# Every second transfer of weights issued by GpSimd on its own queue

### Which function is being tuned?

```python
cond = jax.nn.silu(c)
mod = cond @ w_ada[l] + b_ada[l]                 # (2048) @ (2048, 12288)
sh1, sc1, g1, sh2, sc2, g2 = jnp.split(mod, 6, axis=-1)
u = _modulate(x, sh1, sc1)
y = _hybrid_mixer(u, w_in[l], ..., w_out[l])     # w_in (2048, 6160), w_out (2048, 2048)
x = _post_norm(ALPHA * x + g1[:, None, :] * y, ln1_w[l], ln1_b[l])
u = _modulate(x, sh2, sc2)
y = _peer(u, peer_wq[l], peer_subkeys[l], peer_u[l], peer_v[l])
x = _post_norm(ALPHA * x + g2[:, None, :] * y, ln2_w[l], ln2_b[l])
```

### What does the change do?

The body of SyncE's loop becomes a function `load(eng, n)`. SyncE calls it for the loads with even numbers, GpSimd for those with odd numbers, after its four tiny transfers and ahead of its gathers. Slots, waits, semaphores and the order in which TensorE uses the loads stay. There are 84 loads on each queue. Nothing else is edited, so that the lists of PE, DVE and ACT hold the same instructions.

```diff
+        def load(eng, n):
+
+            name, s = LOADS[n], SLOT[n]
+            before = [m for m in range(n) if SLOT[m] == s]
+            if before:
+                await_used(eng, before[-1])
+            elif s >= 8:
+                eng.wait_ge(job_done, JOB["pu7" if s < 12 else "hv1"] + 1)
+            dst = slots[s][:, :, :]
+            eng.dma_start(dst.rearrange("p k c -> p (k c)") if name[0] in ADA else dst, load_src(name)
+                          ).then_inc(slot_in[s], 16)
+
         @block.sync
...
-            for n, name in enumerate(LOADS):
-                s = SLOT[n]
...
-                    await_used(sp, before[-1])
...
+            for n in range(0, len(LOADS), 2):
+                load(sp, n)
...
                pool.dma_start(b_gate[32 * g:32 * g + HEADS, :], b_gate_d[HEADS * g:HEADS * (g + 1), :]
                               ).then_inc(b_gate_in, 16)
+
+            for n in range(1, len(LOADS), 2):
+                load(pool, n)
 
             waited = 0
             last_expert = pool.to_reg(NE - 1)
```

More of the change, by code:

```diff
@@ L429, in _ @@
             sp.dma_start(x_halo[:, :], x_halo_d).then_inc(halo_in, 16)
-            for n, name in enumerate(LOADS):
-                s = SLOT[n]
-                before = [m for m in range(n) if SLOT[m] == s]
-                if before:
-                    await_used(sp, before[-1])
[L436 to L440, removed]
+            for n in range(0, len(LOADS), 2):
+                load(sp, n)
             for i in range(2):
```

### What did one profiled run look like?

The page is one execution under the profiler, slowest core; times in us unless marked ns, Lnnn a source line. Parts: engine busy times, 40 slices in busy tenths (PEclk is TensorE's granted clock), DMA queues, the critical chain, the costliest instruction groups (busy, mean ns, idle before and its releaser), DMA issues.

```text
span 947.5 us, 10181 instructions; the slowest of 8 cores (940.2 to 947.5 us)
## 1 busy us (share of the span) xinstructions
PE 674.0 (71%) x3460; PEld 327.5 (35%) x3460; DVE 310.4 (33%) x613; ACT 209.8 (22%) x419; POOL 202.5 (21%) x167
## 2 busy tenths in 40 slices
PE   0567668899999998998856944533634549998874
PEld 0221014556425653223212312423634316433321
DVE  4101001302231111001122579977889994000003
ACT  0630041210001101012002215888409203000000
POOL 4000000000000000000000125899313382554410
PEclk9985559679887887899887975776757869999998
DMA  8999999999999999999999999999999999999990
GB/s 261 343 306 345 341 338 324 341 339 341 329 342 325 333 335 341 311 333 339 341 328 335 338 338 334 335 337 338 325 336 336 335 331 337 319 337 332 325 304 27
DMA packets 46444, 306.31 MB, mean 323 GB/s; under 512 B 8527, under 2 KB 8527, under 8 KB 9321
## 3 DMA queue, kind: packets, MB, share of 16 engines
q1 hardware_dynamic: 25005, 181.17, 57.1%
q0 software_dynamic: 19712, 121.74, 38.5%
q10 hardware_dynamic: 1676, 2.75, 0.9%
HBM read 325.99 MB, written 0.52 MB: 345 GB/s over the span
## 4 chain that ended last, share of the span: by engine, by line
DMA 35%; PE 32%; DVE 14%; issue 11%; POOL 4%; ACT 1%; SPq 1%; DVEq 1%; ACTq 0%; POOLq 0%
DMA slot<-w_ada 14%; DMA slot<-w_in 8%; DMA gathered<-peer_v,index 7%; PE ps L1149 5%; PE ps L1226 5%; PE ps L1368 4%; DVE gathered L968 4%; PE ps L1205 4%; PE ps L1510 3%; DMA gathered<-peer_u,expert 3%; POOL gathered L502 3%; DMA slot<-w_out 3%; PE ps L1320 2%; PE ps L1208 2%; PE ps L1497 2%
## 5 line engine op out<-in xcount | busy, mean ns | idle before, releaser
L502 POOL DMA_INDIRECT gathered<-peer_u,expert x64 | 115.1, 1798 | 619.9 <-DVEq L959 526.6
L1149 PE MATMUL ps<-slot,cond_pad 128*32 128x512 f32 x704 | 127.4, 841 | 78.5 <-DMA slot<-w_ada 78.5
L968 DVE SCALAR_TENSOR_TENSOR gathered<-gathered,u_twice 128x2048 f32<-128x2048 f32 x64 | 144.8, 2290 | 20.2 <-DMA gathered<-peer_u,expert 13.8
L1510 PE MATMUL ps<-gathered,w_slot 128*64 128x512 f32 x512 | 113.5, 594 | 16.8 <-DMA gathered<-peer_v,index 14.8
L510 POOL DMA_INDIRECT gathered<-peer_v,index x64 | 71.9, 1123 | 73.6 <-PE ps L1510 56.7
L1149 PEld LDWEIGHTS ps<-slot,cond_pad 128*32 128x32 f32 x704 | 21.5, 129 | 158.3 <-issue 157.6
L1510 PEld LDWEIGHTS ps<-gathered,w_slot 128*64 128x64 f32 x512 | 42.2, 137 | 87.1 <-issue 87.1
L646 ACT ACTIVATE hot<-iota,minus_id 128x128 f32<-128x128 f32 x176 | 53.2, 388 | 10.2 <-DVEq L998 7.2
L1105 DVE TENSOR_TENSOR z<-ps,g_row 128x512 f32<-128x512 f32 x2 | 1.4, 682 | 132.2 <-PE ps L1510 132.2
L709 DVE TENSOR_TENSOR mods<-ps,mods 128x512 f32<-128x512 f32 x6 | 4.2, 692 | 123.3 <-PE ps L1149 123.0
L1476 PE MATMUL ps<-hot_e,hot 128*128 128x128 f32 x128 | 19.9, 322 | 29.3 <-ACTq L649 21.3
(11 more groups left out here) (287 smaller groups left out, 750.1 us busy)
## 6 DMA issues: line engine op xcount, KB each, us to landing
slot<-w_ada SPq DMA_DIRECT2D x88, 1024.0 KB, 22.3
slot<-w_in SPq DMA_DIRECT2D x44, 1024.0 KB, 21.2
slot<-w_out SPq DMA_DIRECT2D x16, 1024.0 KB, 25.6
slot<-w_q SPq DMA_DIRECT2D x16, 1024.0 KB, 31.9
gathered<-w_ada POOLq DMA_DIRECT2D x8, 1024.0 KB, 19.0
xn<-x_nat SPq DMA_DIRECT2D x4, 1024.0 KB, 12.4
slot<-w_kt SPq DMA_DIRECT2D x4, 1024.0 KB, 18.7
sk_t<-subkeys ACTq DMA_DIRECT2D x1, 1024.0 KB, 10.9
```

Source lines behind the costliest of these rows:

```text
L502: pool.indirect_dma_start(gathered[s][:, :], None, pu_d[:, :], bass.IndirectOffsetOnAxis(ap=expert[:, j:j + 1], axis=0)).then_inc(gathered ...
L968: dve.scalar_tensor_tensor(gathered[s][:, :], gathered[s][:, :], 1.0, u2_twice[:, :], ALU.mult, ALU.mult, accum_out=dots[:, j:j + 1]).then ...
L1149: mm = pe.matmul(ps[32 * c:32 * c + 32, ADA_BANK, :], cond_pad[:, k, :], w[:, c, :], start=k == 0, stop=k == KD - 1)
L1510: mm = pe.matmul(outs[c], w_slot[:, chunk, :], gathered[s][:, c * CH:(c + 1) * CH], start=j == 0, stop=j == CHUNKS - 1)
```

### How fast was the old version?

| | us |
|---|---|
| median of 3 runs | 947.7 (946.41 to 948.03) |
| profiled execution, device time | 949.03 |
| its span, slowest core (core 1) | 947.5 |
| spans of the 8 cores | 940.2 to 947.5 |
| PE / DVE / ACT / POOL busy | 674.0 / 310.4 / 209.8 / 202.5 |
| moved by DMA | 306.31 MB, mean 323 GB/s |

### What happened to the run time?

The edit hardly moved the run time (+0.34%).

The changed kernel takes 952.06 us in the median of nine runs, the kernel before 947.67 in nine beside them; the ratio is 1.0034, 95% interval [1.0021, 1.0047]. That is 2.0 to 4.5 us slower, so it is slower by more than 0.2%, where no change was forecast. The profiled execution took 949.24 us, 2.8 under its median and only 0.2 over the profiled one before (949.03): the two traces show where time moved, but not the loss of the medians.

The account below looks back on a forecast made before the run. The prediction took DMA bytes by rate to bound the kernel. Its terms, 0 + 0 + 0 + 0, left the median at 947.7 us (949.0 for a profiled execution), with a range of 944.5 to 953 us.

Parts of the forecast that it names:

- What bounds the kernel: Whole kernel: DMA engines hardly rest, so time is bytes by rate; 334 GB/s for weights, 332 for gathers.
- SyncE and GpSimd: Issue lists: SyncE loses 84 issues (28 us), GpSimd gains 84 (0.576 us each, 48 us); 0 on the path, gathers start unchanged.
- The start: First loads beside x and the halo: 0 taken, with one transfer (3.14 us) late as upper bound.
- The landing order: Weights: paired landing makes even loads 3.14 us later, covered by the line; 0 taken, 2.4 us gained to 6.3 lost.
- B: 54 to 60 us, TensorE just back from the transposes: the line is short, a rest of 0.84 us.
- A: 384 to 390 us, first quarter of four chunks: a rest of 1.59 us, with 8.0 us margin covering a 3.14 us delay.
- The rate with two queues at once: Weights, judged from gathers beside last weights (541 to 563 us): 334.4 GB/s in both, so 0; bounds 6.2 us either way.
- GpSimd's queue is slower: Rival over the 520 us of weights: 3.1 to 6.2 us lost, 950.8 to 953.9 us; chance 0.08.
- The other two rivals: At A and B: lists drift apart, 950.8 to 954.0 us, chance 0.14; or rests close, 945.3 us, chance 0.12.

Follow-up runs that it names:

- before_again: The kernel before, unchanged, run once more on one chip beside the changed kernel: ratio 1.0000 [0.9970, 1.0030].
- after_third: The changed kernel run a third time, against the kernel before on the same chip: ratio 1.0009 [0.9991, 1.0027], mean over the cores +1.4 us.
- pairs_one_line: Kernel before, still one queue, but the odd load of each pair issued ahead of the even: ratio 1.0021 [0.9988, 1.0053], mean over the cores +0.4 us.
- by_twos: Changed kernel, but the two lists take turns by two loads instead of one: ratio 1.0097 [1.0062, 1.0133] to the kernel before, mean over the cores +5.3 us.
- stream_two: The 168 loads without computation, every second issued by GpSimd: median 533.23 us, mean over the cores 530.18, against 528.26 with all on SyncE.
- stream_pool: The 168 loads without computation, all issued by GpSimd: mean over the cores 530.40 us, against 528.45 with all on SyncE on that chip.
- the three repeats on other chips: The changed kernel, unedited, run three more times against the kernel before: ratios 1.0024, 1.0009 and 1.0010.
- stream_one: The 168 loads without computation, eight slots, all issued by SyncE, control for the split between two queues: median 531.71 us, mean over the cores 528.26.
- the stream kernels: The whole kernel cut to its 168 loads without computation, differing in which engine issues them: means over the cores from 528.26 to 530.49 us.
- halves_one: Each load cut into two halves, both issued on SyncE's one queue, against the kernel before: ratio 1.0287 [1.0238, 1.0336].

### Why was the prediction wrong?

**What bounds the kernel: right.** The share stays at 0.99 to 1.00, so the time is bytes by rate. That is why a small loss of rate went straight into the time.

**SyncE and GpSimd: right.** GpSimd's 84 issues took 0.527 us, not 0.576, so 44 us in all, and none was on the path. The gathers waited for VectorE and not for GpSimd's loads. Whether the first gather stayed where it was is open: 542.8 against 545.1 us in the first pair of traces, 541.2 against 540.8 in the second.

**The start: right.** Over the first 71 us, three slices of the page, the eight cores average 305.4 GB/s before and 304.9 after: 0.2%, 0.1 us.

**The landing order: right in sum, incomplete in its places.** From rows of all cores, the rests (6 us each, one less the mean share) were at B 0.19 us before and 0.16 after; at A 0.87 and 0.61; near 222 us, the place that was not named, 0.02 and 0.41. Together 0.1 us more, where 0 was taken and -2.4 to +6.3 allowed. These places are not fixed, though: in before_again and after_third A has no rest in either, nor has the place near 222 us more than 0.1 us. That lateness of a single transfer is nearly covered fits pairs_one_line, which lost 0.4 us (0.5); by_twos suggests that two are not.

**The rate with two queues at once: this step failed.** It read 334.4 GB/s in both stretches, "so 0". stream_two measured what it wanted: -0.44% in the rate, 1.9 us; the whole kernel lost 0.3 to 0.4% from 20 to 500 us, which makes 1.6 to 2.1 of 520 us. The row could not have shown it. In the 22 us from 541 the eight cores stray from 330 to 339, a standard deviation of 3.0, so their mean is known to 1.1 GB/s, 0.3%, as much as the effect. And there the second queue carried gathers, not loads. A mean over cores was taken as exact because it came out even; its bound of 6.2 us was honest, its value was not known.

**The rivals.** "GpSimd's queue is slower" had a price (950.8 to 953.9) that holds the 952.06, but by luck: its cause is wrong, since that queue alone is as fast, and its 3.1 to 6.2 us are more than the 1.6 to 2.1 that the rate is worth. The page "DMA: Bandwidth & Descriptors" of the Trainium skill, section "Latency and other measured facts", guesses that software-made descriptors slow two of the engines; stream_pool, where all loads are of that kind, moves 342 GB/s, so no run here shows it. The same page of the Trainium skill, section "Rules for kernel authors", says that spreading transfers over issuing engines brings no bandwidth and saves only issue time: the traces agree, and add that it cost 0.3 to 0.4%. The other two rivals did not come: the lists stayed less than a load apart, since on the page's core an odd load, issued 1.3 us after its even neighbour in the median, landed 2.0 us before it on the mean (pieces of w_ada took 19.4 us from issue to landing against 23.5), and on the other cores between 1.7 us before it and 1.5 us after; and A's rest shrank by 0.3 us only for one near 222 us to open.

**What stays open.** The rate explains 1.6 to 2.1 us. The first comparison has 3.2 (2.0 to 4.5), the three repeats on other chips 2.3, 0.8 and 0.9. Whether the rest of the first is the slowest core's share of rests like the one near 222 us, or chance, no run settles. Nor is it known why taking turns costs, in short rests and in bytes per busy time: no view shows single engines.

### What carries over to other kernels?

Where the DMA engines are busy all the time, a second queue has nothing to give: its issue time was hidden already, and with both queues full the engines of these kernels moved 0.3 to 0.4% less than with either one alone. If you must split loads that are used in order, take turns one by one: turns of two cost this kernel another 3.3 us, which its loads without computation did not show. And before a rate is read off a short stretch, work out how far its cores stray; an even mean over a noisy row is no measurement, and a kernel with the transfers alone gives the number to 0.1%.

### What did the runs show of the hardware?

- Eight loads of 1 MiB in flight, one queue: 341.5 to 342 GB/s a core with all eight cores reading, from SyncE's queue or GpSimd's alike; alternating between both, 340.1; every fourth on GpSimd's, 340.6 (the stream kernels).
- Pieces of 4 KB a row, cut from rows of 8 KB: 320 to 330 GB/s against 337 to 341 for whole rows on the same chip, at the same share (halves_one, pairs_one_line). Twice the transfers for the same bytes made the whole kernel 2.9% slower on one queue.
- An issue of 1 MiB took GpSimd 0.527 us, SyncE 0.328 us (medians of stream_pool and stream_one).
